# A two-layer block on one core: one order for all four stages, and a work plan that counts the length of gathers and weight loads

**Trace summary.** The page is one execution under the profiler, slowest core; times in us unless marked ns, Lnnn a source line. Parts: engine busy times, 40 slices in busy tenths (PEclk is TensorE's granted clock), DMA queues, the critical chain, the costliest instruction groups (busy, mean ns, idle before and its releaser), DMA issues.

```text
span 3534.0 us, 37718 instructions
## 1 busy us (share of the span) xinstructions
PE 3147.8 (89%) x11456; PEld 2016.3 (57%) x11456; DVE 2527.1 (72%) x6162; ACT 969.1 (27%) x2106; POOL 2063.3 (58%) x2114
## 2 busy tenths in 40 slices
PE   8989999979998999978998999888998987777776
PEld 7778756645775656545775656455775642222222
DVE  6566598887666897877557888887667899445445
ACT  2332234243211333323112333333111332111111
POOL 1010265676656665667656665666656666777774
PEclk9989999989998999989999999889999998999998
DMA  4345699999999999999999999999999999999997
GB/s 176 108 176 181 233 408 402 388 407 396 400 409 409 409 375 397 398 398 409 409 409 409 407 380 381 379 406 402 405 409 409 409 358 374 409 410 410 409 409 307
DMA packets 363512, 1305.56 MB, mean 369 GB/s; under 512 B 40432, under 2 KB 44912, under 8 KB 363184
## 3 DMA queue, kind: packets, MB, share of 16 engines
q0 software_dynamic: 298960, 1087.79, 78.2%
q1 hardware_dynamic: 64352, 215.35, 15.9%
HBM read 1288.30 MB, written 14.68 MB: 369 GB/s over the span
## 4 chain that ended last, share of the span: by engine, by line
PE 55%; DMA 18%; DVE 15%; POOL 6%; issue 5%; ACT 1%; DVEq 0%; SPq 0%; ACTq 0%; POOLq 0%
PE ps L955 21%; PE ps L1173 21%; DMA heap<-table_v,heap 15%; POOL heap L913 6%; DVE heap L2123 6%; PE ps L1110 3%; DMA heap<-table_u,heap 3%; PE ps L1015 2%; PE ps L1094 2%; DVE heap L1821 1%; PE ps L1072 1%; PE ps L1054 1%; PE ps L1060 1%; PE ps L1123 1%; DVE temp L1723 0%
## 5 line engine op out<-in xcount | busy, mean ns | idle before, releaser
L1173 PE MATMUL ps<-heap 128*128 128x512 f32 x3212 | 1600.6, 627 | 300.2 <-DMA heap<-table_v,heap 191.1
L2123 DVE CUSTOM_DVE_ANT_0 heap<-heap,ps 128x1024 f32<-128x1024 f32 x1024 | 1237.1, 1213 | 301.8 <-DMA heap<-table_u,heap 294.3
L913 POOL DMA_INDIRECT heap<-table_v,heap x1024 | 1015.8, 992 | 658.3 <-PE ps L1173 445.8
L913 POOL DMA_INDIRECT heap<-table_u,heap x1024 | 1012.0, 988 | 464.6 <-issue 238.1
L1173 PEld LDWEIGHTS ps<-heap 128*128 128x128 f32 x3212 | 602.2, 197 | 1007.0 <-issue 741.5
L955 PE MATMUL ps<-hT,ring 128*128 128x256 f32 x3840 | 889.6, 381 | 11.1 <-DVE hT L1940 6.1
L955 PEld LDWEIGHTS ps<-hT,ring 128*128 128x128 f32 x3840 | 731.5, 191 | 220.1 <-issue 128.0
L1821 DVE SCALAR_TENSOR_TENSOR heap<-heap 128x1024 f32<-128x1024 f32 x214 | 275.1, 1285 | 315.2 <-issue 215.6
L1448 ACT ACTIVATE heap<-ident,heap 128x128 f32<-128x128 f32 x803 | 295.2, 394 | 508.4 <-PE ps L1173 302.8
L1468 ACT ACTIVATE heap<-heap 128x8 f32<-128x8 f32 x128 | 26.7, 208 | 464.5 <-DVE heap L2123 463.9
L1110 PE MATMUL ps<-temp,ring 128*128 128x256 f32 x640 | 150.3, 383 | 1.5 <-ACT temp L1323 1.0
(11 more groups left out here) (257 smaller groups left out, 2632.8 us busy)
## 6 DMA issues: line engine op xcount, KB each, us to landing
ring<-weights SPq DMA_DIRECT2D x344, 512.0 KB, 7.4
ring<-ssm_par SPq DMA_DIRECT2D x48, 512.0 KB, 7.1
heap<-table_u,heap POOLq DMA_INDIRECT x1024, 11.4
heap<-table_v,heap POOLq DMA_INDIRECT x1024, 11.4
ssm_par<-heap POOLq DMA_DIRECT2D x20, 512.0 KB, 6.6
ring<-weights SPq DMA_DIRECT2D x20, 256.0 KB, 7.5
xT<-x_cm SPq DMA_DIRECT2D x2, 1024.0 KB, 9.3
ssm_par<-heap POOLq DMA_DIRECT2D x8, 256.0 KB, 2.9
```

The source lines that it names most:

```text
L913: pool.indirect_dma_start(rows[:, j, :], None, table, bass.IndirectOffsetOnAxis(expert[:, tile % 2, k:k + 1], 0)).then_inc(landed, 16)
L1173: mm = pe.matmul(ps[:, SUM_BANK + half, :], diag[:, PE_TURN[v] % DIAGS, :], rows_v[:, v % NV, half * 512:(half + 1) * 512], start=(k == 0) ...
L2123: dve.tensor_tensor_reduce(row, row, token, 1.0, 0.0, ALU.mult, ALU.add, act_st[:, g % 3, pick % GROUP:pick % GROUP + 1]).then_inc(dotted, 1)
```

**Timings so far.**

- time, median of 3: 3522.27 us (3520.77 to 3531.32)
- profiled execution, its own time: 3535.89 us
- its span: 3534.0 us
- PE / DVE / ACT / POOL busy: 3147.8 / 2527.1 / 969.1 / 2063.3 us
- moved by DMA: 1305.56 MB, mean 369 GB/s
- mean granted TensorE clock: 0.956

**Task.**

```python
for l in range(DEPTH):
    h = rmsnorm(x, norm1_g[l])
    z = h @ w_in[l]
    u_pool, u_ssm, q, k, v, gate_logits = jnp.split(z, offsets, axis=-1)
    y_pool = pool_branch(u_pool, ...) @ pool_proj[l]
    y_ssm = ssm_branch(u_ssm, ...) @ ssm_proj[l]
    y_attn = attention_branch(q, k, v, positions) @ attn_proj[l]
    g = jax.nn.sigmoid(gate_logits).reshape(B, L, N_BRANCHES, D)
    merged = g[:, :, 0] * y_pool + g[:, :, 1] * y_ssm + g[:, :, 2] * y_attn
    x = x + merged @ w_out[l]
    h2 = rmsnorm(x, norm2_g[l])
    x = x + peer_ffn(h2, ...)
...
# peer_ffn, for each token:
v1, i1 = lax.top_k(s1, 16); v2, i2 = lax.top_k(s2, 16)
top_s, pos = lax.top_k(cand_s, 16)            # of 16 x 16 sums
a = jnp.einsum('cd,ckd->ck', hx, u_tab[e])
out = jnp.einsum('ck,ckd->cd', g * jax.nn.gelu(a), v_tab[e])
```

**Modification.** One order for all stages: pooling first, attention with its gates between the heads, then the state-space part. The cuts of `temp` are laid out anew for it, so several waits fall away. The first stage reads its state-space tables from SBUF instead of loading them back. The first half of the input comes in two loads. In the planner a slot lasts 2.6 us instead of 3.1, gets 1.28 us more on PE and DVE for each weight piece that the work in it brings, and what is spent over a budget is taken from the next slot; which sums of v rows go to VectorE follows another rule.

```diff
-def first_order():
+def stage_order(u):
...
+    fill = [[("v", u, 1), ("v", u, 2)], [("mix", u, 0), ("mix", u, 1)] + pair(0, 0), pair(1, 0), pair(2, 0), pair(3, 0)]
+    if u == 0:
+        fill += [[("ssm_u", u, 0), ("ssm_u", u, 1)], weigh(0)[:8], weigh(0)[8:10]]
+    else:
+        fill += [[("ssm_u", u, 0)], [("ssm_u", u, 1)], []]
+    out += attention_order(u, att, fill) + prep(1)
+    out += [("ssm_x", u, 0), ("ssm_x", u, 1)] + pair(0, 2) + [("ssm_y", u, 0), ("ssm_x", u, 2), ("ssm_x", u, 3)]
+    out += ([] if u else weigh(0)[10:]) + pair(1, 2) + [("ssm_y", u, 1)] + pair(2, 2)
+    out += [(kind, u, i) for i in range(2) for kind in ("glu_gate", "glu_val")] + pair(3, 2)
     for mm in range(4):
         out += pair(mm, 1)
-    return out + weigh(1) + [("out", 0, i) for i in range(4)] + [("mean", 0, 1)] + query_order(0)
+    return out + ([] if u else weigh(1)) + [("out", u, i) for i in range(4)] + [("mean", u, 1)] + query_order(u)
...
-def stage_order(u):
-    out = [("squares", u, 0), ("mean", u, 0), ("ssm_u", u, 0), ("ssm_u", u, 1)]
-    out += [("inject", u)] if u % 2 else []
-    out += [(kind, u, i) for kind in ("q", "k", "v") for i in range(3)]
...
+    if kind in ("ssm_x", "ssm_y") and u == 0:
+        return []
...
-SLOT_US = 3.1
+SLOT_US = 2.6
+PIECE_US = 1.28
...
+        due = queue["TOP"] and PICKS * queue["TOP"][0][0][1] + TOPK * queue["TOP"][0][0][2] < u + SOON
...
-            slot["v_on"] = "DVE" if v % PICKS % 2 == 1 and v % PICKS < PICKS - 1 and not queue["TOP"] and (at < len(order) or v >= TILES * PICKS - 24) and (v < PICKS or ready([(("drain", v // PICKS - 1), 1)], s)) else "PE"
+            tile_open = v < PICKS or ready([(("drain", v // PICKS - 1), 1)], s)
+            waiting = sum(weight_of(item, part)[1] * n for name in ("DVE", "SPIN") for item, part, n, _ in queue[name])
+            slot["v_on"] = "DVE" if v % PICKS % 2 == 1 and v % PICKS < PICKS - 1 and not due and waiting < 2.0 and tile_open \
+                and (at < len(order) or v >= TILES * PICKS - 24) else "PE"
...
-        pe = SLOT_US - (1.75 if slot["v"] is not None and slot["v_on"] == "PE" else 0.05) if busy else FREE_US
-        dve = max(0.45, SLOT_US - (1.45 if slot["u"] is not None else 0) - (1.35 if slot["v"] is not None and slot["v_on"] == "DVE" else 0)) if busy else FREE_US
+        pe = SLOT_US - (1.75 if slot["v"] is not None and slot["v_on"] == "PE" else 0.05) - pe_over if busy else FREE_US
+        dve = SLOT_US - (1.35 if slot["u"] is not None else 0) - (1.3 if slot["v"] is not None and slot["v_on"] == "DVE" else 0) - dve_over if busy else FREE_US
...
-            pe -= k * cost
+            length = len(pieces_of(item)) * PIECE_US / weight_of(item, 0)[0] * k
+            pe -= k * cost - (length if busy else 0)
+            dve += length if busy else 0
...
+        pe_over, dve_over = (max(0.0, -pe), max(0.0, -dve)) if busy else (0.0, 0.0)
...
-            sp.dma_start(xT[:, :, 0:N], x_cm[:, 0, :].rearrange("p (k t) -> p k t", t=N)).then_inc(x_landed[0], 16)
+            for part in range(2):
+                sp.dma_start(xT[:, 4 * part:4 * part + 4, 0:N],
+                             x_cm[:, 0, 4 * part * N:4 * (part + 1) * N].rearrange("p (k t) -> p k t", t=N)).then_inc(x_landed[part], 16)
...
-                    name = ("par", f"tb{m}")
+                    if u:
+                        tb = lambda at: piece(u, ("par", f"tb{m}"), at, P)
+                    else:
+                        pe.wait_ge(tb_copied, 2 * m + 2)
+                        tb = lambda at: tb_stage[:, m, at:at + P]
```

More of the change, by code:

```diff
@@ L82, in link @@
         self.settle()
-def first_order():
[L91 to L95, removed]
-    weigh = lambda layer: [("tb", layer, m, half) for m in range(4) for half in range(2)] + [("wt", layer, m) for m in range(4)]
[L97 to L103, removed]
+def stage_order(u):
+    pair = lambda mm, b: [("branch", u, mm, b), ("gate", u, mm, b)]
+    prep = lambda layer: [(kind, layer) for kind in ("pa", "pb", "pd", "ptb", "pca", "ptab")] if u == 0 else []
+    weigh = lambda layer: [("tb", layer, m, half) for m in range(4) for half in range(2)] + [("wt", layer, m) for m in range(4)]
+    out = [("squares", u, 0), ("mean", u, 0), ("pool_u", u, 0)] + ([] if u else [("angles", 0)])
+    out += [("pool_u", u, 1), ("windows", u)] + prep(0) + ([("inject", u)] if u % 2 else [])
+    out += [(kind, u, i) for kind in ("q", "k") for i in range(3)] + ([] if u else [("masks", 0)]) + [("v", u, 0)]
+    att = [(2 * (u % 2) + T, h) for T in range(2) for h in range(SLOTS)]
+    fill = [[("v", u, 1), ("v", u, 2)], [("mix", u, 0), ("mix", u, 1)] + pair(0, 0), pair(1, 0), pair(2, 0), pair(3, 0)]
[7 more added lines that the diff above has]
+    out += [(kind, u, i) for i in range(2) for kind in ("glu_gate", "glu_val")] + pair(3, 2)
@@ L112, in attention_order @@
         out += [("att_s", u, T, h, g) for g in range(3)] + [("att_e", u, T, h)]
-        out.append(fill[n][0])
+        out += fill[n][:1]
         if n:
@@ L118, in attention_order @@
     return out + [("att_o", u) + att[-1]]
[L121 to L126, removed]
 def query_order(u):
@@ L264, in prior @@
     if kind == "ptab":
-        return [end("pb", u)]
-    if kind in ("ptb", "pca"):
+        return [end("pb", u)] + ([end("ssm_x", 0, 3)] if u else [])
+    if kind == "pca":
+        return [end("pd", u)] + ([(("ssm_y", 0, 1), 0)] if u else [])
+    if kind == "ptb":
         return [end("pd", u)]
@@ L280, in whole_order @@
 def whole_order():
[L281 to L284, removed]
+    return [item for u in range(STAGES) for item in stage_order(u)]
 ORDER = whole_order()
@@ L409, in make_plan @@
     finals = deque(range(len(FINALS)))
+    pe_over = dve_over = 0.0
     def ready(keys, s):
@@ L509, in make_plan @@
         run("ACT", act, s, slot["ACT"])
-        due = queue["TOP"] and PICKS * queue["TOP"][0][0][1] + TOPK * queue["TOP"][0][0][2] < u + SOON
         for name in ("TOP", "DVE", "SPIN", "PREP") if due else ("DVE", "SPIN", "TOP", "PREP"):
             dve = run(name, dve, s, slot["DVE"])
+        pe_over, dve_over = (max(0.0, -pe), max(0.0, -dve)) if busy else (0.0, 0.0)
         if slot["u"] is not None:
@@ L593, in tcut @@
             return temp[:, at:at + n]
-        by_stage = lambda first, others: [first] + [others] * (STAGES - 1)
-        qT = by_stage(vtok[:, 2:4, :].rearrange("p i c -> p (i c)").rearrange("p (m t) -> p m t", t=N),
-                      tcut(0, 1536).rearrange("p (m t) -> p m t", t=N))
         merged = tcut(0, 2048).rearrange("p (m t) -> p m t", t=N)
         qh = tcut(0, 1024).rearrange("p (i s t) -> p i s t", i=2, s=2)
-        u4 = by_stage(kT[:, 0:4, N:L].rearrange("p m (a c) -> p m a c", c=CH),
-                      tcut(1536, 1024).rearrange("p (m a c) -> p m a c", a=4, c=CH))
@@ L602, in trunk @@
[L602 to L617, removed]
@@ L618, in trunk @@
-        gluT = tcut(7936, 1024).rearrange("p (m t) -> p m t", t=N)
-        sum_a = tcut(7936, 1088).rearrange("p (g t) -> p g t", g=4)
-        attnT = tcut(9024, 512).rearrange("p (m t) -> p m t", t=N)
+        pool_in = tcut(0, 4 * (HIST + N)).rearrange("p (g t) -> p g t", g=4)
+        sum_a = tcut(1088, 1088).rearrange("p (g t) -> p g t", g=4)
+        sig = tcut(2048, 1024).rearrange("p (i t) -> p i t", t=2 * N)
+        attnT = tcut(3072, 512).rearrange("p (m t) -> p m t", t=N)
+        qT = tcut(3584, 1536).rearrange("p (m t) -> p m t", t=N)
@@ new lines, in trunk @@
+        gated = tcut(3584, 512)
+        rate = tcut(4096, 256).rearrange("p (a c) -> p a c", c=CH)
+        glu_sigmoid = tcut(4352, 512)
+        sum_b = tcut(5120, 1088).rearrange("p (g t) -> p g t", g=4)
+        mixT = tcut(5120, 1024).rearrange("p (g t) -> p g t", t=N)
+        u4 = tcut(5120, 1024).rearrange("p (m a c) -> p m a c", a=4, c=CH)
+        srow = tcut(6208, 1280)
+        rot = tcut(6208, 1024).rearrange("p (i t) -> p i t", t=N)
+        gluT = tcut(6208, 1024).rearrange("p (m t) -> p m t", t=N)
@@ L621, in trunk @@
+        turn_c = tcut(7488, 512)
+        turn_s = tcut(8000, 512)
+        pT = tcut(7488, 1280)
+        weigh_d = tcut(8768, P)
+        state = tcut(7232, 2 * 2 * 4 * (CH + 1)).rearrange("p (i s a c) -> p i s a c", i=2, s=2, a=4)
+        ssmT = tcut(8272, 1024).rearrange("p (m t) -> p m t", t=N)
         log_in = sb("log_in", [P, DEPTH, PAIRS])
@@ L686, in trunk @@
         ps = ctx.enter_context(nc.psum_tensor("ps", [P, 8, 512], F32))
-        x_landed = [sem(f"x_landed{half}") for half in range(2)]
+        x_landed = [sem(f"x_landed{part}") for part in range(3)]
         pos_landed = sem("pos_landed")
@@ L811, in run_sp @@
                 if c == 4:
-                    sp.dma_start(xT[:, :, N:L], x_cm[:, 1, :].rearrange("p (k t) -> p k t", t=N)).then_inc(x_landed[1], 16)
+                    sp.dma_start(xT[:, :, N:L], x_cm[:, 1, :].rearrange("p (k t) -> p k t", t=N)).then_inc(x_landed[2], 16)
```

(76 more changed lines are left out.)

**Forecast.** The prediction took the DMA engines to bound the kernel from about 440 us on, TensorE close behind. Sum: 3522 - 40 (holes) - 12 (first stage) = 3470 us, range 3432 to 3520.

**Effect.** Run time went up by 0.58%.

The changed kernel takes 3552.44 us (median of 10 runs, 3547.55 to 3556.03); the kernel before, timed beside it, 3532.91 us (3520.77 to 3539.52, 10 runs). The ratio is 1.0058, with an interval of 1.0044 to 1.0072: slower by about 20 us, or 0.6%. The profiled execution has a span of 3556.6 us (before 3534.0), moves 1299.17 MB (before 1305.56), and keeps PE busy for 3015.1 us, DVE for 2654.1, ACT for 951.2 and POOL for 2092.2.

A forecast was written before the change was run, and what follows sets the result against it.

The forecast's parts named there:

- 67 us of holes: Slices 5 to 38: GB/s shortfall below 409, where top-k work and gathers meet on VectorE; 67 us could be won.
- the new planner gives back 40 of the 67 us: From slice 5 on: 2.6 us slots, carried excess and more sums on VectorE win 40 us; some top-k bursts stay.
- the first stage becomes 12 us shorter: Ahead of the gathers: tables read from SBUF end waits of 5.9 and 7.0 us, split input load adds little; 12 us.
- the new order of the later stages moves no bytes: Later stages: the new order of work moves no bytes and should itself be worth nothing.
- the danger: Three stage borders: late queries stop gathers 25 us each, about 3585 us; strongest way to slower (slower in all 0.13).

**Why the prediction was wrong.**

The forecast was faster by 52 us, 3522 to 3470; the change made the kernel 20 us slower (3552.4 us, against 3532.9 of the kernel before beside it). **The main cause is the new order of the later stages, which puts the weights of the state-space output part on the ring buffer whose table VectorE's rotation still reads.** The load queue waits for the rotation, and the last of the loads then lands 9.4 to 11.7 us after its issue. TensorE stands six times, 79.4 us in all, before that part's first matmul, with the sums of the gathered v rows, and so the next gathers, behind it. With the buffer given back early, and the rotation no later or earlier than before, the kernel took 3487.4 us, 65 us less; with the old planner and the new order the kernel took 3564.0 us, with the six waits again (89.1 us).

A small reckoning places the loss in all of the kernels; it is bookkeeping from their traces, and the causes come from the runs. "Holes" is the shortfall below 409 GB/s in slices 5 to 38, divided by 409 and times the slice's length.

| | first gather, us | holes, us | sum | span, us |
|---|---|---|---|---|
| before | 409.7 | 67 | 477 | 3534.0 |
| changed | 397.2 | 98 | 495 | 3556.6 |
| changed, buffer given back early | 397.2 | 29 | 426 | 3485.5 |
| changed, load's time in the plan | 397.1 | 48 | 445 | 3506.4 |
| new planner alone | 412.4 | 34 | 446 | 3503.5 |
| new order alone | 392.5 | 115 | 507 | 3563.9 |

The span less the sum lies between 3057 and 3062 us in all six rows: once gathers run, time is bytes at 409 GB/s plus holes, and nothing else moved it by more than 5 us.

- That the DMA engines bound the kernel from 440 us on, and that 67 us of holes are all there is to win without moving fewer bytes: right. It also says what could be lost, which the forecast did not use. The longer stretches settle at 409 GB/s, with a DMA share of 1.03 from 1600 to 1800 us.
- That the new planner gives back 40 of the 67 us: right in kind, 33 us by size. Alone it took the holes from 67 to 34 us, and the time down by 28 us. In the changed kernel the last top-k stretch (2800 to 3000 us) went from 371 to 404 GB/s, with VectorE busy for 184 us against 186.
- That the first stage becomes 12 us shorter: right by the number (the first gather is issued at 397.2 instead of 409.7 us), but in part by luck. The forecast added up two waits for tables, 5.9 and 7.0 us, and a little from the split input load. In the traces the first wait only changed its cause (TensorE now waits 5.7 us for the rotation), and the input load's 1.4 us are gone by 122 us. The second wait gave 6.6 us, and the matmuls behind it 5.0 more, which the forecast did not have: they ran at a granted clock of 1.00 with no stop before them, and at 0.50 behind the stop. With the planner of before, the new order and first stage issue the first gather at 392.5 us.
- **That the new order of the later stages moves no bytes and "should itself be worth nothing": this is the step that failed.** The forecast put the term at nothing because it counted bytes and not buffers. The pieces are the same, but three others now lie between a rotation's table and the output weights that follow it. The distance from the table to the first of these weights goes from three pieces to six, and six is the ring. Together with the shorter first stage, and with the planner of before, the order took the holes from 67 to 115 us, 48 us more, of which the first stage gave 17 us back. Without the hold the term is indeed about nothing: 29 us of holes with the buffer given back, 34 with the new planner in the old order. It could be counted ahead of any run: list the pieces in the new order, and for each that is read late, look at the one six places on. The two waits of 5.9 and 7.0 us in the first stage, which the forecast took as a gain, were this hold already, as that stage had the order that the change gives to all.
- That the danger was gathers standing still at the stage borders because queries come late: not seen. The new losses lie inside the stages, at the state-space part, and not at their ends.

The parts do not add: planner alone -28 us, order alone +32 us, together +20 us and not about +5. With the new planner on top of the new order the holes fall only from 115 to 98 us. Of these 98 us, 69 go when the buffer is given back early, and a plan that does not know of the loads' 9 to 12 us cannot close them. Where the plan was made to start the held part five slots later, the kernel took 3506.1 us.

**What to carry to other kernels.**

When weights go through a ring, the order of the work is also an order of buffers: a piece that one engine reads for long blocks the piece a ring's length behind it, and with an in-order load queue all that follow (here ca0 behind tab0, six pieces on, and with it ca1 and wt0). Write the pieces down in both orders and compare the distances before calling a reordering free.

A plan made ahead for in-order engines must count the time from a buffer's release to the landing of its next load, here 9 to 12 us; else work that could run stands behind a wait (3552.4 us, and 3506.1 with five slots for it in the plan). Where one resource bounds the kernel, add up its shortfall slice by slice: it gives the most that a change can win without moving fewer bytes, and places each loss. And where an engine waits for a load, ask what held the load back: here two short waits in the first stage showed the hold before the change spread it to the other stages.

**What the runs showed of the hardware.**

Behind the six waits of the changed kernel TensorE also ran at half the clock. Windows of 10 us, in the wait of 14.9 us before 880.11 us and behind it:

```profile
870.00:880.00 10.00, 0.00 (x0) 0.00 (x0) 9.51 (x38) 0.00 (x0) 4.68 (x5) 0.50 1.02 411
880.00:890.00 10.00, 9.89 (x45) 9.89 (x46) 0.09 (x2) 0.00 (x0) 0.00 (x0) 0.50 0.86 341
```

The granted clock is 0.50 in both, and in the second one TensorE is busy for 9.89 of 10 us; from 892 to 900 us it is 0.99. In all six places the output part starts at 0.50, behind waits of 4.5 to 15.7 us; its matmuls of line 1047 take 421 ns there in the median, and none takes less:

```profile
L1047 PE MATMUL ps<-temp,ring x96: 421/421/447, 880.1 to 2553.9; 128*128 128x64 f32 x96
```

This median alone does not price the wait. In the kernel whose plan counts the load it is 275 ns, but where the buffer is given back early it is 421 ns too. There TensorE had stopped for 4.8 to 5.7 us, for rows of table_v, shortly before three of the six blocks, which then ran at a granted clock of 1.00, 0.50 and 0.90, and for 2.6 to 3.5 us, for the rotation, right before the other three, which fell to 0.50 within about 2 us of their start. A cleaner pair is the second half of the output part in the first stage, the same matmuls in both kernels: 10.3 us at a granted clock of 0.50 behind a stop of 7.3 us (before), and 5.3 us at 1.00 behind none (changed).

A load of 512 KB from `ssm_par` took 5.9 us from issue to landing (median of 12) in the first stage of the kernel before, where the DMA engines moved 179 GB/s in the mean of 0 to 450 us. In the later stages of the same kernel, beside the gathers (400 GB/s from 440 to 3500 us), it took 8.6 us (median of 36), and in the changed kernel 9.1 us. So the loads issued beside the gathers also took longer to land.
